# Expert loop of a two-layer mixture-of-experts block: down products before row turns

## The edit

In TensorE's body of the loop, the row turns of pass i+1 with their wait on the gather move behind the down products of pass i-1 with theirs. Nothing else is changed, on any engine.

```diff
                 def body(i, turn, odd, turns16):
                     (was, was_landed), _, (now, now_landed) = entries(i - 1, 3)
+                    pe.wait_ge(g_act, i + CREDIT)
+                    pe.wait_ge(g_dve, i + CREDIT)
+                    pe.wait_ge(y_act, i + CREDIT)
+                    pe.wait_ge(y_dve, i + CREDIT)
+                    by_buffers(was, down_products, was_landed, 0, 2 * NB)
                     with pe.If(odd < 1):
                         pe.wait_ge(gathered[1], turn * 16 + 16)
                         turn_rows(1)
                     with pe.Else():
                         pe.wait_ge(gathered[0], turn * 16 + 32)
                         turn_rows(0)
-                    pe.wait_ge(g_act, i + CREDIT)
-                    pe.wait_ge(g_dve, i + CREDIT)
-                    pe.wait_ge(y_act, i + CREDIT)
-                    pe.wait_ge(y_dve, i + CREDIT)
-                    by_buffers(was, down_products, was_landed, 0, 2 * NB)
                     pe.wait_ge(hidden, i + (1 + CREDIT))
                     turn_hidden()
```

## What the kernel has to compute

```python
def _moe_routed(h, idx, wts, wg, wu, wd):
    ...
    def step(acc, blk):
        tok, w, e = blk
        xb = h_pad[tok]
        y = (jax.nn.silu(xb @ wg[e]) * (xb @ wu[e])) @ wd[e]
        return acc.at[tok].add(y * w[:, None].astype(y.dtype)), None
    ...

def _moe(h, w_r, b_r, wg, wu, wd, swg, swu, swd):
    idx, wts = _route(h, w_r, b_r)
    return _moe_routed(h, idx, wts, wg, wu, wd) + _swiglu(h, swg, swu, swd)
```

## Baseline

| | before |
|---|---|
| median of three runs | 3086.08 us (3083.96 to 3092.29) |
| profiled execution, its own time | 3083.22 us |
| its span | 3081.4 us |
| TensorE busy (PE) | 2691.6 us, 87% |
| VectorE busy (DVE) | 1126.7 us, 37% |
| ScalarE busy (ACT) | 574.0 us, 19% |
| gate and up products (L1453) | 821.2 us, 3584 matmuls |
| down products (L1463) | 419.1 us, 1824 matmuls |
| row turns (L1438) | 126.3 us, 912 matmuls |
| 866 to 1690 us (passes of the first layer) | PE 787.49 us busy, DMA share 0.87, 294 GB/s |
| 2320 to 3031 us (passes of the second layer, and the route before them) | PE 627.12 us busy, DMA share 0.89, 331 GB/s |

### One profiled run, no edit

How to read it: one execution, slowest core, us unless ns; L and a number is a source line. 1 busy time by engine, 2 the same in 40 slices (tenths; PEclk the granted TensorE clock), 3 DMA queues, 4 the chain that set the end, 5 groups by cost and what they waited for, 6 DMA issues and landing times. The chain is left out here.

```text
span 3081.4 us, 44285 instructions
## 1 busy us (share of the span) xinstructions
PE 2691.6 (87%) x13505; PEld 1387.1 (45%) x13506; DVE 1126.7 (37%) x3283; ACT 574.0 (19%) x1306; POOL 389.8 (13%) x312
## 2 busy tenths in 40 slices
PE   6999989896879999999997588999976989899894
PEld 3576565654433333333332266666642333333331
DVE  2443461523333333333332643452432322323223
ACT  2222231311011111111111331331210111111111
POOL 0000001001012222222221200001010111122121
PEclk9999999996989999999998799999978989999997
DMA  6120203015187998999994502211145899998983
GB/s 254 53 86 28 101 24 135 1 42 188 51 311 232 359 324 272 324 308 320 325 360 123 196 1 86 83 57 65 35 148 219 330 374 380 366 391 283 375 326 103
DMA packets 109039, 619.21 MB, mean 201 GB/s; under 512 B 22800, under 2 KB 27152, under 8 KB 69264
## 3 DMA queue, kind: packets, MB, share of 16 engines
q1 hardware_dynamic: 75248, 530.30, 44.0%
q0 software_dynamic: 33696, 87.63, 11.8%
HBM read 578.84 MB, written 77.99 MB: 213 GB/s over the span
## 5 line engine op out<-in xcount | busy, mean ns | idle before, releaser
L1453 PE MATMUL ps<-wgu,xT 128*64 128x512 f32 x3584 | 821.2, 612 | 58.0 <-DMA wgu<-in_exp_gu 50.5
L1453 PEld LDWEIGHTS ps<-wgu,xT 128*64 128x64 f32 x3584 | 259.0, 141 | 525.5 <-issue 523.6
L1463 PE MATMUL ps<-wd,hiddenT 128*64 128x512 f32 x1824 | 419.1, 601 | 13.0 <-issue 11.9
L535 PE MATMUL ps<-w_in,hT 128*128 128x512 f32 (+5 forms) x1152 | 372.2, 482 | 14.5 <-PEq L485 3.7
L1389 POOL DMA_INDIRECT ffn_rows<-Y,six x114 | 182.5, 1601 | 1159.5 <-issue 791.8
L1612 DVE TENSOR_TENSOR hidden<-silu,ps 128x256 f32<-128x256 f32 x112 | 47.1, 421 | 734.1 <-ACT silu L1552 734.1
L535 PEld LDWEIGHTS ps<-w_in,hT 128*128 128x128 f32 x1152 | 218.4, 197 | 157.2 <-issue 137.8
L1463 PEld LDWEIGHTS ps<-wd,hiddenT 128*64 128x64 f32 x1824 | 128.2, 137 | 224.6 <-issue 224.6
L1552 ACT ACTIVATE silu<-ps 128x256 f32<-128x256 f32 x112 | 43.0, 384 | 828.3 <-PE ps L1453 828.3
L1606 DVE TENSOR_SCALAR Y<-ps,wc 128x512 f32<-128x512 f32 x114 | 85.6, 751 | 201.5 <-PE ps L1463 201.5
L1438 PE MATMUL ps<-cst,X 128*128 128x128 f32 x912 | 126.3, 282 | 36.3 <-DMA X<-h_rows,gix 20.3
(11 more groups left out here) (459 smaller groups left out, 2892.3 us busy)
## 6 DMA issues: line engine op xcount, KB each, us to landing
wgu<-in_exp_gu SPq DMA_DIRECT2D x128, 2048.0 KB, 12.2
wd<-in_exp_d SPq DMA_DIRECT2D x128, 1024.0 KB, 11.2
ada_start<-in_ada_w SPq DMA_DIRECT2D x8, 1024.0 KB, 13.3
w_in<-in_w_in SPq DMA_DIRECT2D x4, 2048.0 KB, 10.0
w_in<-in_w_out SPq DMA_DIRECT2D x4, 2048.0 KB, 11.9
aw_0A<-in_ada_w SPq DMA_DIRECT2D x6, 1024.0 KB, 4.9
aw_0B<-in_ada_w SPq DMA_DIRECT2D x6, 1024.0 KB, 4.9
aw_0C<-in_ada_w SPq DMA_DIRECT2D x6, 1024.0 KB, 4.8
```

The costliest lines, as they stand in the source:

```text
L535: last = pe.matmul(pp[i % 2][:, at:at + c1 - c0], hT[:, k, i * P:(i + 1) * P], wg[g % 2][:, k, c0:c1], start=(k == 0), stop=(k == KD - 1))
L1453: last = pe.matmul(ps[h * HB:(h + 1) * HB, 0, :], xT[:, k, h * HB:(h + 1) * HB], wgu[w[h]][:, k, :], start=(k == 0), stop=(k == KD - 1))
L1463: last = pe.matmul(ps[h * HB:(h + 1) * HB, 1 + c, :], G[:, f, h * HB:(h + 1) * HB], wd[w[h]][:, f, c * 512:(c + 1) * 512], start=(f == 0), ...
```

## On the chip

New time over old: 1.1074, so slower.

| | before | after |
|---|---|---|
| median, us | 3085.02 (3083.9 to 3092.29) | 3419.26 (3411.71 to 3422.07) |
| ratio to before | 1 | 1.1074, 95% interval 1.1049 to 1.1099 |
| span of the profiled execution, us | 3081.4 | 3420.2 |
| mean granted clock of TensorE over the span | 0.937 | 0.911 |

The change makes the kernel slower by 334 us, close to double the +176 us that were forecast and outside the forecast range.

The account below looks back on a forecast made before the run. It took TensorE to bound the passes: 128 us for the first layer, 86 us less 45 us for the second and some 7 us for branches gave about +176 us, 3262 us, with a range of 3195 to 3325 us.

Parts of the forecast that it names:

- TensorE bounds the passes: In the first layer, TensorE's matmuls follow each other almost without a gap, one pass taking about 12.3 us.
- the xT copy and the writing of `mark` lie under the down products before: VectorE's xT copy and `mark` end at 1168.63 us, while the down products run until 1170.14 us, costing TensorE nothing.
- `mark` ends about 2.06 us behind the row turns and the list starts 0.15 us later: After the change, VectorE still writes `mark` behind xT, 2.06 us after the row turns; TensorE's list follows 0.15 us later.
- The wait's share of the forecast: Growth per pass: 64 first-layer passes at 2.0 us, 128 us; 48 second-layer passes at an estimated 1.8 us, 86 us.
- Longer passes give waits back: Longer passes give weight transfers and gathers more time; 45 us taken off the second layer's 86 us, leaving 41 us.
- The gate and up products start about 0.22 us behind the list's start: On TensorE, gate and up products start about 0.22 us after the token list, 2.4 us behind the row turns.
- some 7 us for branches in all: Added to the sum for branches ahead of the gate and up products, if no longer run through early.
- no term for the clock: The sum held only the growth of passes, waits given back and branches; TensorE's clock was not mentioned.

## Looking back

### Why the prediction missed the size

The change makes the kernel slower by 334 us (3085.02 to 3419.26 us), and the main cause is that TensorE's token list (small products that need `mark`) now waits in every pass for `mark`, which VectorE writes. TensorE's row turns (transposes of the gathered rows) now come last before the token list; VectorE copies the turned rows to xT first and writes `mark` behind that. With VectorE writing `mark` first and TensorE in the changed order the kernel took 3179.3 us, so 240 of the 334 us hang on that one place in VectorE's order; of the 94 us that are left, most go with the gate and up products' wait for xT, 110.1 us of idle time in that kernel. With TensorE in its old order and `mark` written late, it took 3441.67 us, in one run.

The prediction said slower, by this mechanism, at 3262 us (+176). Point by point:

- TensorE bounds the passes, and the xT copy and the writing of `mark` lie under the down products before: right. Moving the cover away put the list's wait into every pass, 1.90 us in the first layer and 1.63 us in the second.
- `mark` ends about 2.06 us behind the row turns and the list starts 0.15 us later: right for `mark`, and nearly so for the list. In the changed kernel's pass the row turns end at 1172.85 us, `mark` at 1174.91 us, and the list starts at 1174.97 us, 0.06 us later. The wait's share of the forecast (128 and 86 us for the two layers, which also held the start of the products) answers to 199.6 us measured. VectorE keeps its order even while it has nothing to do: it stood idle for 4.73 us ahead of the xT copy with `mark` next behind it. That agrees with the Trainium skill, "TensorE: Matmul & The Clock Gate", section Architectural detail, on engine queue depths, which calls VectorE's queue a strict first-in first-out.
- Longer passes give waits back, put at 45 us: right in size. The waits for weights fell by 43.0 us and those for gathered rows by 5.0 us (20.3 to 15.3).
- The gate and up products start about 0.22 us behind the list's start, with some 7 us for branches in all: this step failed. They started 0.96 us behind it in that pass, and the idle time ahead of them put down to issue (time in which the engine waited for nothing that the profile shows) grew by 79.2 us. Before, the products followed the list without idle time, so the branches that pick the weight buffer had been run through under earlier matmuls; now TensorE's sequencer stands at the wait for `mark`, and the branches begin when that ends. With the branches resolved ahead of the wait, this idle time vanished and the kernel took 3302.21 us. The trace of the changed kernel shows 0.53 to 1.02 us of this idle time in a pass, 0.78 us in the mean of 108. Four compare-and-branch instructions stand between list and products in the program. By the Trainium skill, "Advanced Engine Details and Errata", Control Flow Timing, each takes about 108 ns, an estimate of 0.43 us in all; the trace's 0.53 to 1.02 us are larger.
- The sum has no term for the clock: this step failed too, and it is the largest miss. The gate and up products took 105.3 us more for the same matmuls. After the idle time of the pass shown, the granted clock stood at 0.50, 1.2 GHz, in the first 2.10 us of the gate and up products, which then took 8.59 us in place of 7.09 us; 77 of 109 passes took over 8.3 us, and the rest kept 7.1 us. With the idle time filled by transposes that nobody reads, the clock stayed at 1.00 in the first layer and the kernel took 3325.45 us. The Trainium skill, "TensorE: Matmul & The Clock Gate", section HAM oscillation, describes a loop in which a recurring wait for transfers, of about 3 to 5 us, lowers the clock in every round. This trace agrees in that the fall recurs, with the clock at 0.92 over 600 us of first-layer passes where it was 1.00 before; it differs in that a wait of 1.90 us and about 0.7 us behind the list were enough, and not in every pass, and the measurement decides.
- The branches ahead of the down products, now first in the body, left 19.6 us more of idle time; but 16.0 us of such idle time ahead of the row turns, which were first before, are gone, so this is no miss of weight.

So the two terms that were left out or nearly so, the clock (105.3 us) and late branches (79.2 and 19.6 us, less 16.0 us), make up 188 us, where the forecast had 7, which is 181 us too little. The list's wait came out 14 us below its share, the waits given back are 3 us more, and the hidden turns took 6 us less; together that is the 158 us by which the forecast fell short. The parts don't add up singly: shortening the idle time also gives back clock, so the branches alone returned 117 us and the filling alone 94 us.

### What to carry to other kernels

When the order on one engine changes, follow each thing it needs through the other engine's own order, and not only the data that is visibly passed: a small side product queued behind the copy can be what ends the wait. A wait that is uncovered can cost more than its own length: here control flow that was run through early started behind it (79.2 us), and recurring idle time went with a lower clock of TensorE for the work that followed (105.3 us). Price all three, and look for a reorder of the other engine before judging the change; here `mark` ahead of the copy took back 240 of the 334 us, and the kernel was still 3% slower than before.

### What the runs showed of the hardware that was not expected

The same idle time did not give the same clock in every pass. With 1.90 us of waiting ahead of a 0.30 us token list and about 0.7 us behind it, 77 of 109 passes took over 8.3 us for their gate and up products and 32 kept 7.1 us; the granted clock was 0.92 over 1000 to 1600 us. With the 1.90 us alone (branches ahead of the wait) it was 0.94. With about 1.2 us ahead of the gate and up products and up to 1.4 us ahead of the down products (`mark` written first), or with the wait cut to 0.59 us and about 0.7 us behind it (idle time filled), it was 1.00. These runs don't tell the length of one idle stretch from the idle time of a pass as a whole. TensorE doing 165.0 us more of useless transposes made the kernel 94 us faster than leaving it idle.
